# Attention's inverse softmax sums through DRAM instead of through TensorE, and transposes put into TensorE's stops

**Profile.** One profiled execution on the slowest core, in us unless ns is written; L12 is line 12 of the kernel. 1 busy time (PEld: TensorE's weight loads), 2 busy tenths in 40 slices (PEclk: granted clock), 3 DMA queues, 4 the chain that ended last, 5 costly groups with the idle time before them and its releaser, 6 DMA issues. The chain is left out here.

```text
span 1793.5 us, 31995 instructions
## 1 busy us (share of the span) xinstructions
PE 1698.6 (95%) x12432; PEld 1597.7 (89%) x12432; DVE 907.5 (51%) x1861; ACT 829.0 (46%) x1757; POOL 248.2 (14%) x292
## 2 busy tenths in 40 slices
PE   6999998999999989999989999999989999899998
PEld 6999997888988879999989999998778888799998
DVE  6554585405767773263454445331067777723631
ACT  5432343516788971241443323321178888712310
POOL 0000000001445540000000000000024555300000
PEclk9999998999999999999999999999999999999999
DMA  6055468536567845010324344553287767250221
GB/s 201 24 181 159 145 166 229 168 101 183 150 167 195 206 114 212 31 60 30 114 87 130 108 131 134 148 140 96 82 188 166 183 162 172 68 200 31 77 71 36
DMA packets 189255, 235.25 MB, mean 131 GB/s; under 512 B 15206, under 2 KB 158326, under 8 KB 189105
## 3 DMA queue, kind: packets, MB, share of 16 engines
q1 hardware_dynamic: 187776, 229.38, 45.1%
q0 software_dynamic: 896, 2.96, 0.6%
q10 hardware_dynamic: 432, 0.85, 0.1%
HBM read 153.42 MB, written 77.63 MB: 129 GB/s over the span
## 5 line engine op out<-in xcount | busy, mean ns | idle before, releaser
L1826 PE MATMUL g_sums<-g_area,g_a_hi 128*128 128x256 f32 (+1 forms) x3520 | 646.1, 284 | 2.3 <-PEq L106 2.3
L1826 PEld LDWEIGHTS g_sums<-g_area,g_a_hi 128*128 128x128 f32 x3520 | 544.9, 189 | 2.7 <-issue 2.7
L1826 PE MATMUL g_sums<-g_area,g_a_lo 128*128 128x256 f32 (+1 forms) x1760 | 497.7, 283 | 0.0
L1826 PEld LDWEIGHTS g_sums<-g_area,g_a_lo 128*128 128x128 f32 x1760 | 330.9, 188 | 0.0
L1148 PE MATMUL g_sums<-g_area 128*128 128x320 f32 (+20 forms) x864 | 200.7, 348 | 8.9 <-PEq L106 4.7
L700 PE MATMUL pa_acc<-g_area,g_a_hi 128*128 128x256 f32 (+2 forms) x1024 | 206.1, 298 | 3.0 <-DVE g_area L221 2.5
L221 DVE TENSOR_TENSOR g_area<-g_w_raw,g_area 128x1024 fp32r<-128x1024 f32 (+4 forms) x90 | 113.6, 1266 | 124.2 <-ACT g_area L215 124.1
L700 PEld LDWEIGHTS pa_acc<-g_area,g_a_hi 128*128 128x128 f32 x1024 | 165.8, 193 | 4.0 <-issue 3.2
L1148 PEld LDWEIGHTS g_sums<-g_area 128*128 128x128 f32 (+3 forms) x864 | 140.0, 194 | 14.9 <-issue 5.5
L700 PE MATMUL pa_acc<-g_area,g_a_lo 128*128 128x256 f32 (+2 forms) x512 | 151.0, 295 | 0.0
L1301 DVE CUSTOM_DVE_ANT_0 fox_prob<-g_sums,fox_shade 128x128 f32<-128x128 f32 (+7 forms) x128 | 96.2, 753 | 70.2 <-PE g_sums L1148 68.8
(11 more groups left out here) (236 smaller groups left out, 2890.8 us busy)
## 6 DMA issues: line engine op xcount, KB each, us to landing
g_w_raw<-in_fox_w_in SPq DMA_DIRECT2D x16, 1024.0 KB, 5.9
g_area<-f_q SPq DMA_DIRECT2D x48, 256.0 KB
g_area<-f_k SPq DMA_DIRECT2D x48, 256.0 KB
g_w_raw<-in_ab_w_in SPq DMA_DIRECT2D x10, 1024.0 KB, 5.8
ab_v<-s_v SPq DMA_DIRECT2D x16, 512.0 KB, 3.7
g_area<-s_q SPq DMA_DIRECT2D x32, 256.0 KB
g_w_raw<-in_pe_gate_w SPq DMA_DIRECT2D x8, 1024.0 KB, 5.3
f_v<-m_pr SPq DMA_DIRECT2D x32, 256.0 KB, 2.3
```

The source lines that it names most:

```text
L1826: last = nc.tensor.matmul(dst, a[:, k, t * P:(t + 1) * P], w[:, k0 + k, 0:n], start=(k == 0 and a is m_hi and w is w_hi), stop=(k == kt - ...
```

**Timings so far.**

| what | value |
|---|---|
| time, median of 3 runs | 1790.41 us (1789.33 to 1794.32) |
| the profiled execution, its own time | 1795.25 us |
| span of its profile | 1793.5 us |
| TensorE matmul busy | 1698.6 us, 95% of the span |
| VectorE busy | 907.5 us, 51% |
| ScalarE busy | 829.0 us, 46% |
| GpSimd busy | 248.2 us, 14% |
| mean granted TensorE clock | 0.987 of full speed |
| DMA, mean | 131 GB/s; hardware queue busy 45.1% of 16 engines' span |

**Computes.**

```python
DEPTH = 2            # one layer of each kind is run; x is (1, 1024, 1024)

def blocked(q, k, v, scale, logit_fn):      # every head, 128 queries at a time
    s = einsum("bqhd,bkhd->bhqk", q_i, k) * scale
    pr = softmax(logit_fn(s, b_i), axis=-1)
    return einsum("bhqk,bkhd->bqhd", pr, v)

# layer 0: u = rms_norm(h) ; z = u @ ab_w_in
#   8 MLA heads (chunk-causal mask) and 8 heads in a band of 9 chunks with a relative bias
#   mixed = concat(o_a * silu(g_a), o_b * silu(g_b)) @ ab_w_out
# layer 1: u = rms_norm(h) ; z = u @ fox_w_in
#   16 forgetting heads: s + cum[q] - cum[k], causal
#   mixed = (o_c * silu(g_c)) @ fox_w_out
# after each: h = h + mixed
#             h = h + (p[i] @ pe_w[i]) * sigmoid(rms_norm(h) @ pe_gate_w[i])
```

**Modification.** Three things change. First, except for the last head, the inverse sums of a whole head are taken by one reciprocal, turned by one transpose ([128 queries, 8 tiles] to [8, 128]), copied by ScalarE to `inv_rows`, stored to DRAM by SyncE (4 KB), and loaded back by SyncE with a broadcast to 64 partitions of `inv_all` (256 KB into SBUF for a head). ScalarE's copy of P times V has 256 columns where it had 512, and GpSimd multiplies gate by inverse once for each pair of heads. Second, `fill` puts transposes of the identity, with results that nobody reads, at seven places of stage `pa` (123 in all, 11 of them at its end), three of stage `m` (43, 11 of them at its end) and one of stage `t` (15). Third, the last head of each attention stage multiplies gate by inverse for both heads of the pair in VectorE, ScalarE rounds its high part a step later, and the GpSimd program of stage `fox` begins with a wait for the stores of the stage before.

```diff
+    s_inv = dram("s_inv", [FH, S])
...
                                                             stop=(k == KD - 1 and w is w_lo))
                         last.then_inc(summed, 1)
 
+                    def fill(n, dst):
+
+                        for _ in range(n):
+                            nc.tensor.transpose(dst, ident[:], ident[:])
+
+                    def fill_ahead(n, at):
+
+                        u = next(m for what, m in steps[at:] if what == "a")
+                        for sem, value in acc_free(u):
+                            pe.wait_ge(sem, value)
+                        fill(n, acc[:, banks[u][0], 0:P])
+
+                    STILL = {("xt", 0): 52, ("a", 0): 14}
+                    first = {}
+                    for what, u in steps:
+                        if what == "t":
+                            first.setdefault(units[u][0], []).append(u)
+                    STILL.update({("t", first["lk"][2]): 8, ("t", first["mq"][4]): 14, ("t", first["mk"][0]): 9,
+                                  ("t", first["mk"][3]): 15})
                     pe.wait_ge(made, 2)
-                    for what, n in steps:
+                    for at, (what, n) in enumerate(steps):
+                        if (what, n) in STILL:
+                            fill_ahead(STILL[what, n], at)
                         if what == "xt":
                             x_turn(n)
                         elif what == "a":
@@ -753,6 +775,8 @@
                             unit(n, 1)
                         elif what == "t":
                             turn(n)
+                    tp_ready(len(tp_free))
+                    fill(11, tp[:, len(tp_free) % 2, 0:P])
...
-            both = sp.sb("both", [P, 4, 2, 2 * P])
+            both = sp.sb("both", [P, 4, 2 * P])
+            inv_rows = sp.sb("inv_rows", [NT, 2, P])
+            inv_all = sp.sb("inv_all", [P, S])
...
             neg_max = sp.sb("neg_max", [P, 4])
-            total = sp.sb("total", [P, 4, 2])
-            inverse = sp.sb("inverse", [P, 4, 2])
+            total = sp.sb("total", [P, 2, NT])
...
+            inv_turned, rows_made = sp.sem("inv_turned"), sp.sem("rows_made")
+            inv_out, inv_in = sp.sem("inv_out"), sp.sem("inv_in")
...
@@ -1092,7 +1120,7 @@
                         sync.dma_start(extra[:, b, :], extra_of(hd)).then_inc(in_x[b], 16)
 
                     def load_gate(m):
-                        wait(sync, gi_done, 2 * NU * (m - 1))
...
                         r, other = slice(64 * b, 64 * b + 64), slice(64 - 64 * b, P - 64 * b)
                         sync.wait_ge(taken, uu + 1)
                         wait(sync, joined, uu - 3)
-                        sync.dma_start(across[r, uu % 4, :], both[other, uu % 4, 0, :]).then_inc(moved[uu % 4], 16)
+                        sync.dma_start(across[r, uu % 4, :], both[other, uu % 4, :]).then_inc(moved[uu % 4], 16)
+
+                    def store_inverse(hd):
+                        sync.wait_ge(rows_made, hd + 1)
+                        sync.dma_start(s_inv[hd].rearrange("(t q) -> t q", q=P), inv_rows[:, hd % 2, :]).then_inc(inv_out, 16)
+
+                    def spread_inverse(hd):
+
+                        b, m = hd % 2, hd // 2
+                        sync.wait_ge(inv_out, 16 * (hd + 1))
+                        src = s_inv[hd:hd + 1].rearrange("o (u n) -> o u n", u=NU).to_broadcast([64, NU, 2 * P])
+                        if hd == heads - 2:
+                            sync.dma_start(far[0:64, :, 1, :], src).then_inc(inv_in, 16)
+                            return
+                        wait(sync, gi_done, m)
+                        sync.dma_start(in_units(inv_all[64 * b:64 * b + 64, :]), src).then_inc(inv_in, 16)
 
                     for hd in range(heads):
                         if hd > 1:
                             move(NU * (hd - 2))
+                        if hd > 2:
+                            spread_inverse(hd - 3)
                         if hd > 0:
                             wait(sync, scored, NT * (hd - 1))
                             load_qk(sync, kinds[hd], hd % 2, q_of(hd), k_of(hd), extra_of(hd) if fox else None, in_qk[hd % 2])
...
                             for u in range(1, NU):
                                 move(NU * (hd - 2) + u)
+                            store_inverse(hd - 2)
                         load_v(hd)
-                        if hd % 2 == 0:
+                        if hd == 1:
+                            load_gate(0)
+                        if hd % 2 == 0 and hd > 0:
                             load_gate(hd // 2)
                     for u in range(NU):
                         move(LAST - NU + u)
+                        if u == 0:
+                            spread_inverse(heads - 3)
+                    store_inverse(heads - 2)
+                    spread_inverse(heads - 2)
                     sync.dma_start(w_raw[:, 0:KD * 256].rearrange("q (k n) -> q k n", k=KD),
                                    w_next[:, 0:256].rearrange("(k q) n -> q k n", q=P)).then_inc(pre_w, 16)
...
                             last.then_inc(pieces_turned, 1)
 
                     def spread_sums(uu):
+
+                        hd, u = divmod(uu, NU)
                         wait(pe, taken, uu - 1)
+                        wait(pe, rows_made, (uu - 1) // NU if uu - 1 < LAST else 0)
                         wait(pe, last_o, uu - 1 - LAST)
-                        pe.wait_ge(inverted, uu + 1)
-                        for i in range(2):
-                            last = nc.tensor.transpose(pv[:, uu % 2, 1, i * P:(i + 1) * P],
-                                                       inverse[:, uu % 4, i:i + 1].to_broadcast([P, P]), ident[:])
-                        last.then_inc(spread, 1)
+                        if uu >= LAST:
+                            pe.wait_ge(inverted, hd + u + 1)
+                            for i in range(2):
+                                last = nc.tensor.transpose(pv[:, uu % 2, 1, i * P:(i + 1) * P],
+                                                           inverse[:, hd % 2, 2 * u + i:2 * u + i + 1].to_broadcast([P, P]), ident[:])
+                            last.then_inc(spread, 1)
+                        elif u == NU - 1:
+                            pe.wait_ge(inverted, hd + 1)
+                            nc.tensor.transpose(pv[:, uu % 2, 1, 0:P], inverse[:, hd % 2, :], ident[:]).then_inc(inv_turned, 1)
 
                     def times_v(uu, part_of):
...
                     def exp(s):
                         t = s % NT
                         act.wait_ge(maxed, s + 1)
+                        if t == 0:
+                            wait(act, inverted, s // NT - 1)
                         if not biased[s]:
                             wait(act, pieces_turned, piece(s - 2) if s >= 3 else 0)
                         p = in_pieces(prob[:, s % 3, :], s)
                         src = p if biased[s] else in_banks(scores[:, t % 2, :], s)
                         nc.scalar.activation(p, src, ACT.Exp, bias=neg_max[:, s % 4:s % 4 + 1],
                                              scale=-1.0 if biased[s] else 1.0,
-                                             accum_out=total[:, s // 2 % 4, s % 2:s % 2 + 1]).then_inc(exped, 1)
+                                             accum_out=total[:, s // NT % 2, t:t + 1]).then_inc(exped, 1)
 
                     def evacuate(s):
...
 
                     def take_pv(uu):
 
+                        hd, u = divmod(uu, NU)
                         act.wait_ge(pv_done, uu + 1)
-                        act.wait_ge(spread, uu + 1)
                         if uu >= LAST:
-                            dst, src = far[64:P, uu % NU], pv[0:64, uu % 2]
-                        else:
-                            wait(act, gi_done, uu - 3)
-                            wait(act, joined, uu - 3)
-                            dst, src = both[:, uu % 4], pv[:, uu % 2]
-                        nc.scalar.activation(dst, src, ACT.Copy).then_inc(taken, 1)
+                            act.wait_ge(spread, u + 1)
+                            nc.scalar.activation(far[64:P, u], pv[0:64, uu % 2], ACT.Copy).then_inc(taken, 1)
+                            return
...
                         if s < TILES:
                             exp(s)
                         m = s // (2 * NT) - 1
-                        if s % (2 * NT) == 11 and 0 <= m < NPAIR - 1:
+                        if s % (2 * NT) == 14 and 0 <= m < NPAIR - 1:
                             give(m)
-                        if s % 2 == 1 and (s - 7) // 2 >= LAST:
-                            give_last((s - 7) // 2 % NU)
+                        if s % 2 == 0 and LAST <= (s - 8) // 2 < LAST + NU - 1:
+                            give_last((s - 8) // 2 % NU)
+                        if s == TILES + 5:
+                            give_last(NU - 1)
                         part = s - TILES - 1
                         if 0 <= part < W_READY:
```

(115 more changed lines are left out.)

**Estimate beforehand.** TensorE was taken to bound nearly the whole kernel, attention included, with ScalarE close behind. The sum was 1790.4 - 18 (spreading) - 8 (fills' gain) + 2 (fills' cost) + 2 (last head and fox's wait) = 1768 us, between 1755 and 1783.

**Effect.** Slower: a run takes 1.6% more time than it did.

The changed kernel takes 1817.67 us (median of 4, 1815.08 to 1819.21) against 1789.87 us before (median of 4). The ratio is 1.0164, with a 95% interval from 1.013 to 1.0198: slower by about 28 us, where 1768 us and a range of 1755 to 1783 had been forecast.

What follows compares the result with a forecast made beforehand.

Steps and rivals of the forecast that it cites:

- the spreading: In both attention stages: 210 fewer transposes at 0.109 us are 22.9 us, of which about 80%, 18 us, was counted as gain.
- the fills: 181 added transposes, mostly where TensorE waits anyway: expected to give back 8 us through the granted clock and cost 2.
- the last head's later rounding: At the last head of an attention stage: ScalarE's later rounding of its high part may cost 1 us.
- a wait at the start of layer 1: In stage `fox`: GpSimd's new wait for the stores of the stage before may cost 1 us.
- a head later than its data, off the path: In attention: waits of the loads with broadcast come one head after their data, so no cost was counted.
- The broadcast loads: In attention: 256 KB more a head, about 16 GB/s, on a DMA share of 0.64 to 0.71; no cost counted.
- The rival forecast for a slower kernel: In attention: SyncE's DRAM round-trip wait delays next q and k, 1.5 us for each of 30 heads; 1800 us; slower: 0.04.

**Why the prediction was wrong.**

**The main cause.** The change moved GpSimd's gating of a pair of heads from that pair's last unit (a unit is two tiles of 128 queries, a head has four) to the third unit of the next pair, and doubled GpSimd's work there to two operations of 2.4 us in a row, while ScalarE takes the pair's high part only three steps later than before (a step is one tile). ScalarE then stood 37.6 us in all for the gated pair (22.3 and 15.3 us in the two attention stages), the copies that TensorE's next steps need stood behind it, and TensorE's granted clock in attention sank from about 0.99 to 0.94. With the gating alone put two units earlier the changed kernel took 1764.6 us instead of 1817.7. These 53 us turn a gain of 25 us over the kernel before (1789.2 us) into the measured loss of 28.

**How waits of 37.6 us become 52 us of attention.** Between the kernel with the gating put earlier and the changed one, TensorE's waits for VectorE's low part of the transposed probabilities differ by 37.2 us (75.6 less 38.4), and the attention stages by 51.9 us. The other 15 us are longer busy time: the same 3204 recorded matmuls took 461.4 us of TensorE instead of 446.5, at a mean granted clock of 0.94 instead of 0.99 to 1.00. One gap shows how: 6.63 us of idling were followed by six microseconds at 0.50, the lower level, with the same matmul at 0.41 us instead of 0.28. The split is read from the traces; no run had the gaps without the clock's fall.

**What failed in the prediction.** Beyond the spreading and the fills it put a price on two things only, the last head's later rounding and a wait at the start of layer 1, 1 us each, and said of the spread sums that their waits come "a head later than its data, off the path". The move of the gating, for every pair but the last, had no term in the sum at all; it cost 53 us. The description of the change that stands ahead of the prediction names ScalarE's later step for the last head only, but both new places stood in the diff. The stored sums did come in time: SyncE waited 2.1 us for them in the changed kernel. What I weighed were engines and queues, and not the two program orders that meet in one semaphore. Before, GpSimd gated at unit 7 of a pair (counted from 0), and ScalarE wanted it at step 11 of the next pair; the output of unit 7 is copied from PSUM at step 4, so seven steps lay between. After, unit 2 of the next pair is copied at step 10 and ScalarE wants the gated pair at step 14: four steps. In one pair of the first attention stage these four steps were 8.0 us: ScalarE copied unit 2 at 554.65 us and stood ready at 562.60. The work took 13.2 us: 6.9 until the rows had come across, 1.5 for two joins and 4.8 for the two products. The difference is the wait of 5.2 us. The 6.9 us went to the crossing of the rows: in SyncE's order the moves of units 1 and 2 stand behind the loads of the next head's q and k, and from 556 to 562 us the DMA share was 1.03. The move of unit 0 stands ahead of these loads, so the kernel that gates after unit 0 avoids this as well. No run tells the late rows from the doubled product. ScalarE is the engine for which this matters: all that it does for TensorE stands behind that one copy.

**The spreading.** 210 transposes fewer, at 109 ns, were 22.9 us, of which 18 were counted, less 2 for the changes at the last head and at the start of layer 1. With the fills in both kernels and without the wait, all of this together is worth 14.1 us (1778.7 less 1764.6), 62% of the 22.9. The mechanism holds: in the attention stages 209 matmuls fewer are recorded, and TensorE is busy for 20.0 us less (466.4 against 446.5), at a clock of 0.99 to 1.00 in both. The share that reaches the end is smaller than forecast, since TensorE's waits for the low part rose from 29.9 to 38.4 us between these two: a part of the time taken from TensorE turned into waiting for ScalarE and VectorE.

**The fills.** A gain of 8 us less a cost of 2 had been counted; the fills alone gave 10.5 us (1778.7 against 1789.2), so the term was too small by 4.5 us. The granted clock before the first attention stage went from 0.98 to 1.00 on the mean. Without the wait the kernel gains 24.6 us where the sum had 22. That these lie so close is partly luck: the fills gave 4.5 us more than counted, and the rest 1.9 us less.

**The broadcast loads.** They were to be harmless. No run leaves them out, so their own price isn't known; they don't undo the gain: with the gating put earlier the DMA share in attention is 0.82 and 0.77 (0.70 and 0.68 before), and the kernel is still the fastest of all. The rows that cross the partitions do take longer from issue to landing, 5.0 us in the median of layer 0 where it was 3.2 before, and 4.0 in the changed kernel, where GpSimd's gating hangs on them. The rival forecast for a slower kernel, SyncE held up by the round trip through DRAM, has only the 2.1 us in the changed kernel. SyncE did stand 43.3 us for GpSimd's product before the gate loads, but this is another result of the late gating: when ScalarE's high part was put three steps later (and GpSimd's low part a unit later) the SyncE waits stayed at 49.9 us and the time still fell by 42 us.

**What stays open.** The two costs of 1 us for the last head and for the wait at the start of layer 1 weren't measured by themselves. Nor was a run made that shows why the kernel with ScalarE's copy later keeps 11.5 us more than the one with the gating sooner. In its trace ScalarE still waits 8.3 us for the pair and TensorE 5.6 us for q, both in the first attention stage, and SyncE waits 19.7 us for the stored sums, against 4.4 us with the gating sooner. So the round trip through DRAM may have a part in these 11.5 us.

**What to carry to other kernels.**

When work moves from one engine's order to another place, count for each semaphore how many steps lie between the one that gives and the one that takes, before and after, and set against them what the giver itself waits for, loads queued ahead included, and its own new length. Here ScalarE, busy for 45% of the span, held TensorE up by one wait in the middle of its program. A side result that nobody needs soon (here the high part of a gated pair) should be taken late or made early, for an in-order engine makes everything behind it wait. And when a change has several parts, each term should be tested alone: here the fills were worth 10.5 us and the new spreading 14.1, and the moved gating, which came in with the spreading, hid both with a loss of 53.

**What the runs showed of the hardware.**

A wait costs more than its length on TensorE: after 6.63 us of idling the next 6 us ran at a granted clock of 0.50. Over both attention stages 37.2 us of additional waits came with 51.9 us of additional time, and the same 3204 matmuls were busy for 14.9 us longer, at a mean clock of 0.94 instead of 0.99 to 1.00.

Transposes of the identity, whose results nobody reads, can be worth their time: 181 of them, with nothing else changed, took 10.5 us off the kernel, and the mean granted clock ahead of the first attention stage rose from 0.98 to 1.00. 75 more instructions ran in the first 15 us, where TensorE had been busy for 2.7 us. The kernel with the fills alone opens with these transposes:

```profile
1.53 7.96 PE L749 MATMUL pa_acc<-g_ident 128*128 128x128 f32 x52 [1.53 <-POOL g_ident L634]
9.33 1.04 PE L669 MATMUL pa_tp<-g_ident,pa_xr 128*128 128x128 f32 x8
10.20 1.69 PE L749 MATMUL pa_acc<-g_ident 128*128 128x128 f32 x14
```

The first 52 stand 151 ns apart on the mean and the 14 behind them 109 ns (length less the 0.27 us of the last, by the number of steps), so TensorE became faster while it did nothing but transposes.

A 64 KB move between partitions landed 3.2 us (layer 0, median) after its issue before the change and 5.0 us with the gating put earlier, where 256 KB more were loaded for each head.

GpSimd's product of two 128x1024 tiles took 2.34 to 2.40 us, and its sum of 64x256 took 0.73 us in the median. The large one has four times the elements in each partition and eight times in all, and takes 3.3 times as long.
